# Merging the attention heads and the mLSTM of a group into one stage of 16 passes

### What is the reference?

```python
mod = (jax.nn.silu(cond) @ w_ada + b_ada)[..., None, :]
sh1, sc1, g1, sh2, sc2, g2 = jnp.split(mod, 6, axis=-1)
h = _rmsnorm(x, norm1_g) * (1 + sc1) + sh1
mq, mk, mv, mo, gates, q_lat, kv_lat, k_rope = _split_cols(h @ w_in, IN_SIZES)
hm, C_new, n_new, m_new = _mlstm_bidir(mq, mk, mv, gates..., ctx_C, ctx_n, ctx_m)   # 4 heads x 128, two directions
hm = _rmsnorm(hm, mlstm_norm_g) * jax.nn.sigmoid(mo)
ckv = _rmsnorm(kv_lat, kv_lora_g)
q = _mla_queries(q_lat, ...)                  # 8 heads, 64 + 32 rotary
k, v = _mla_keys_values(ckv, k_rope, ...)     # latent group: context keys are appended
ha = _block_attention(q, k, v)                # softmax(q k^T / sqrt(96)) v
x = x + g1 * (jnp.concatenate([hm, ha], axis=-1) @ w_out)
h2 = _rmsnorm(x, norm2_g) * (1 + sc2) + sh2
x = x + g2 * (jnp.square(jax.nn.relu(h2 @ w_mlp_up)) @ w_mlp_down)
```

### What was edited?

The heads and the mLSTM of a group become one stage. It has 16 passes, a pass being half a head (512 queries of S) or half a head's prompts (two of P), and in each pass one full mLSTM unit; `mix_order` lays down for all engines in which order steps of both stand. In S a pass has 18 key tiles; the exponential now covers 128x512, so there are 288 where there were 144, with three score banks and six buffers of exponentials, and scores run four steps ahead. Units of S that only carry state take part in the first 8 passes. PSUM is shared out anew: score banks (3 in S, 2 in P), one bank for the attention output, three for the mLSTM's outputs and updates, and the rest (1 in S, 2 in P) for decay, products, weights and transposes in turn. VectorE copies each attention output out of PSUM; its reciprocal is by ScalarE in P and in the first 8 passes of S and by VectorE in the last 8 of S. The cast of the state and the square of the output go to GpSimd, in S the copies of the turned keys and of the outputs go to VectorE, and a state update becomes two instructions. Gate rows, their state loads, and the later modulation go into the preparation; its query steps are staggered otherwise. All eight blocks of the modulation are computed by feature (2 columns a matmul), and the two gate rows are broadcast at the start of the output projection by 16 matmuls. Gains load in the input stage of each group, and `wo` of S loads after pass 8.

The diff, cut to its core ("..." stands for what is left out):

```diff
+    def shared(g, nst, nml):
+        bank = Box()
+        with ExitStack() as es:
+            bank.st = [es.enter_context(nc.psum_tensor("pst%d_%s" % (i, g), [128, 512], F32)) for i in range(nst)]
+            bank.po = es.enter_context(nc.psum_tensor("ppo_%s" % g, [128, 512], F32))
+            bank.ou = es.enter_context(nc.psum_tensor("pou_%s" % g, [128, 1536], F32))
+            ml = [es.enter_context(nc.psum_tensor("pml%d_%s" % (i, g), [128, 512], F32)) for i in range(nml)]
...
-    ps_x = layout("x", 2, 0, 4)[2][0]
-    ps_p, ps_a, ps_m = layout("p", 2, 2, 2), layout("a", 4, 0, 0), layout("m", 2, 1, 3)
+    ps_p = layout("p", 2, 2, 2)
+    ps_h = {"S": shared("s", 3, 1), "P": shared("q", 2, 2)}
...
+        J.NP = 1 if isS else 2
+        J.NE = 6 if isS else 4
+        J.K, J.LA = (18, 4) if isS else (2, 2)
...
     def prep_order(J):
         feature = [(p, b) for b in range(len(key_blocks(J))) for p in range(4)]
-        for n in range(max(len(feature), J.NK)):
+        every, lag = (2, 3) if J.isS else (1, 2)
+        rows = {0: 0, 3: 1, 6: 2, 9: 3} if J.isS else {0: 0, 2: 1, 4: 2, 6: 3}
+        n = 0
+        while n < max(len(feature), J.NK, 7 * every + lag + 1):
             if n < J.NK:
                 yield "kv", n
             if n < len(feature):
                 yield "kf", feature[n]
...
+            if n in rows:
+                yield "rows", rows[n]
+            if J.isS and n >= 3 and n % 2 and (n - 3) // 2 < 8:
+                yield "mod", (n - 3) // 2
+            n += 1
...
+    def mix_order(J):
+        def beside(p, i):
+            x, y, z = J.full_of[p], J.side_of[p], J.full_of[p - 1] if p else None
...
+            if J.isS:
+                if i == 0:
+                    if y is not None:
+                        yield "U", y
+                    if x.first:
+                        yield "kT", x
+                if i == 1 and p:
+                    yield "inv", p - 1
+                if i == 2:
+                    if z is not None:
+                        yield "e2", z
+                    if x.keeps:
+                        yield "kw", x
+                    yield "D", x
...
+                if i == 5:
+                    yield "S", x
+                if i == 6 and p:
+                    yield "hma", p - 1
...
+                if i == 8:
+                    yield "W", x
+                if i == 10 and z is not None:
+                    yield "hm", z
+                if i == 12:
+                    yield "O", x
...
+        for n in range(16 * J.K):
+            p, i = divmod(n, J.K)
+            if n + J.LA < 16 * J.K:
+                yield "st", n + J.LA
+            if i == 0:
+                yield from beside(p, i)
+            yield "pv", n
+            if i:
+                yield from beside(p, i)
+            if i == J.K - 1:
+                yield "ev", p
...
-                if b in GATES:
-                    for c in range(8):
-                        mm = pe.matmul(ps_x[:, :], lhsT=scT[:, c, k:k + 1].to_broadcast([128, 128]), rhs=w[:, c, :], start=c == 0, stop=c == 7)
+        def modulation(b):
+            ps, freed = sml.take(("ada2", b), ada_dve, "ada2", b)
+            q.wait_ge(*freed)
+            q.wait_ge(*l_wab[2 + b % 2].of(b))
+            by_feature(ps, J.wgb[b % 2]).then_inc(*ada_pe("ada2", b))
...
+        def attended(n):
+            p, h = n // J.K, n // J.K // 2
+            q.wait_ge(*at_dve.of(j, "ev", p - 1))
+            q.wait_ge(*at_act.of(j, "E", n))
+            for kt, q0, col, oc, w, fst, lst in parts(J, n):
+                mm = pe.matmul(po[:, oc:oc + w], lhsT=values(J, kt, h), rhs=J.Eb[n % J.NE][:, col:col + w], start=fst, stop=lst)
+            mm.then_inc(*at_pe(j, "pv", n))
...
+        def decays(x):
+            (pD, _), freed = ml.take((j, "D", x.u), ml_act, j, "D", x.u)
+            q.wait_ge(*freed)
...
+        def update(x):
+            C = J.Cst[x.ci][:].rearrange("p h c -> p (h c)")
+            q.wait_ge(*ml_pe.of(j, "U", x.u))
             if x.state:
...
+                dve.tensor_tensor(out=C[:, 0:387], in0=ou[:, 1024:1411], in1=Cd[:, 0:387], op=ALU.add).then_inc(*ml_dve(j, "C3", x.u))
+                dve.tensor_tensor(out=C[:, 387:516], in0=ou[:, 258:387], in1=Cd[:, 387:516], op=ALU.add).then_inc(*ml_dve(j, "C", x.u))
...
     def tensor_out(q, J):
+        for k in range(2):
+            pb, freed = big.take((j, "gbc", k), oo_act, j, "gbc", k)
+            q.wait_ge(*freed)
+            for c in range(8):
+                mm = pe.matmul(pb[:, c * 128:(c + 1) * 128], lhsT=gt[:, J.cond, k, c:c + 1].to_broadcast([128, 128]), rhs=identf[:], start=True, stop=True)
+            mm.then_inc(*oo_pe(j, "gbc", k))
```

More of the change, by code:

```diff
@@ L247, in plan @@
         J.QT = N("QT", [128, 8, 1024], BF16)
+        J.skr = N("skr", [128, J.NK], F32)
+        J.ssk = N("ssk", [128, J.NK, 8], F32)
+        if isS:
+            J.chains = [(0, 0, list(range(8)), [True] * 8), (1, 0, list(range(15, -1, -1)), [False] * 8 + [True] * 8)]
+            turns = [1, 0] * 8 + [1] * 8
+        else:
+            J.chains = [(d, s, [2 * s + d, 2 * s + 1 - d], [True] * 2) for s in range(4) for d in range(2)]
+            turns = list(range(8)) * 2
+        NCH = len(J.chains)
+        J.Cst = two("Cst", [128, 4, 129], F32, NCH)
+        J.MX = N("MX", [128, 128], BF16)
+        J.ML = N("ML", [64, 128], BF16)
+        J.GX = N("GX", [128, 128], BF16)
+        J.GL = N("GL", [64, 128], BF16)
+        J.WX = N("WX", [128, 128], BF16)
+        J.mb = N("mb", [1, 104], F32)
+        J.TS = N("TS", [128, 3, J.R], F32)
+        rows_end = B.at
         J.Tq = N("Tq", [128, 8, 64], F32)
@@ L273, in plan @@
         if isS:
-            J.chains = [(0, 0, list(range(8)), [True] * 8), (1, 0, list(range(15, -1, -1)), [False] * 8 + [True] * 8)]
-            turns = [1, 1, 0] * 4 + [1, 0] * 4 + [1] * 4
-        else:
[L277 to L280, removed]
+            J.rcp = two("rcp", [128, 512], F32, J.NP)
+            J.Dm = N("Dm", [128, 512], F32)
@@ L357, in plan @@
             x.e = J.ends.index(x.u) if x.last else None
+            x.keeps = not isS or x.next is not None
+            x.cast = x.next is not None and J.units[[y.u for y in J.units if y.ci == x.ci and y.u > x.u][0]].full
+        keeping = [x.u for x in J.units if x.keeps]
+        for x in J.units:
+            x.k = keeping.index(x.u) if x.keeps else None
+            x.above = max((u for u in keeping if u < x.u), default=-1)
+            x.shown = max((u for u in J.fulls if u <= x.u), default=-1)
+        J.keeping = keeping
+        J.full_of = [J.units[u] for u in J.fulls]
+        J.side_of = [J.units[2 * p] if isS and p < 8 else None for p in range(16)]
+        J.K, J.LA = (18, 4) if isS else (2, 2)
         B.at = keep
@@ L423, in prep_order @@
                 yield "kf", feature[n]
[L424 to L433, removed]
-        if J.isS:
-            return [[(kt, 0, 0, 512), (kt, 512, 512, 512)] for kt in range(18)]
-        return [[(2 * s + k, s * 256, (s % 2) * 512 + k * 256, 256) for s in (2 * i, 2 * i + 1) for k in range(2)] for i in range(2)]
+            if n % every == 0 and n // every < 8:
+                yield "q", n // every
@@ new lines, in prep_order, with parts @@
+            if n >= lag and (n - lag) % every == 0 and (n - lag) // every < 8:
+                yield "qT", (n - lag) // every
+            if n in rows:
[3 more added lines that the diff above has]
+            n += 1
+    def parts(J, n):
+        p, i = divmod(n, J.K)
+        if J.isS:
+            return [(i, p % 2 * 512, 0, 0, 512, i == 0, i == 17)]
+        s = 2 * (p % 2) + i
+        return [(2 * s + k, s * 256, k * 256, i * 256, 256, k == 0, k == 1) for k in range(2)]
@@ L575, in tensor_attend, with rows @@
         q.wait_ge(*l_wq.of(j))
-        for what, i in prep_order(J):
-            if what == "kv":
+        R = J.R
+        def rows(k):
+            if k == 0:
+                ps, freed = sml.take((j, "gates"), ml_dve, j, "g")
+                q.wait_ge(*freed)
+                q.wait_ge(*ml_act.of(j, "lf"))
+                pe.transpose(ps[0:R, 0:128], J.G[:, 0, :], identf[:])
+                pe.transpose(ps[0:R, 128:256], J.G[:, 1, :], identf[:]).then_inc(*ml_pe(j, "gates"))
+            elif k == 1:
+                ps, freed = sml.take((j, "ends"), ml_dve, j, "endrow")
+                q.wait_ge(*freed)
+                q.wait_ge(*ml_dve.of(j, "lastc"))
+                for e in range(2):
+                    mm = pe.transpose(ps[0:1, e * 128:e * 128 + R], J.lastc[0:R, e:e + 1], identf[0:R, 0:R])
+                mm.then_inc(*ml_pe(j, "ends"))
+            elif k == 2:
+                ps, freed = sml.take((j, "m0"), ml_dve, j, "m0")
+                q.wait_ge(*freed)
+                q.wait_ge(*ml_dve.of(j, "m"))
+                for b0, back, m0 in J.blocks:
+                    mm = pe.matmul(ps[b0:b0 + 32, 0:1], lhsT=J.mb[0:1, m0:m0 + 32], rhs=J.onesr[0:1, 0:1], start=True, stop=True)
```

(201 more changed lines are left out.)

813 lines of the change are left out of this document (387 added, 426 removed).

### What does the profiler show before the change?

The page is one execution under the profiler, slowest core; times in us unless marked ns, Lnnn a source line. Parts: engine busy times, 40 slices in busy tenths (PEclk is TensorE's granted clock), DMA queues, the critical chain, the costliest instruction groups (busy, mean ns, idle before and its releaser), DMA issues.

```text
span 1634.7 us, 18717 instructions; the slowest of 8 cores (1622.0 to 1634.7 us)
## 1 busy us (share of the span) xinstructions
PE 1210.6 (74%) x6232; PEld 567.8 (35%) x6232; DVE 609.7 (37%) x991; ACT 601.3 (37%) x1106; POOL 395.5 (24%) x308
## 2 busy tenths in 40 slices
PE   0278885678887378576999994695557856799998
PEld 0134442322222145232444442342233432344443
DVE  0113325433332467533333332314325864233333
ACT  1045544569988122212111111555492222111111
POOL 2001100100000234354333422111001336342424
PEclk9999996679999577678999997897665858899999
DMA  9951101000000754092364285100002247505602
GB/s 149 204 120 28 51 1 39 1 1 1 1 0 4 112 78 78 1 206 40 64 103 75 41 181 153 37 12 19 1 1 52 26 84 149 103 12 93 103 1 103
DMA packets 61553, 103.30 MB, mean 63 GB/s; under 512 B 12244, under 2 KB 32212, under 8 KB 61460
## 3 DMA queue, kind: packets, MB, share of 16 engines
q0 software_dynamic: 35680, 64.02, 24.1%
q1 hardware_dynamic: 25780, 38.10, 8.5%
HBM read 152.94 MB, written 11.68 MB: 101 GB/s over the span
## 4 chain that ended last, share of the span: by engine, by line
PE 61%; ACT 12%; DVE 9%; DMA 8%; issue 7%; POOL 2%; POOLq 1%; another core or an unknown queue 0%; DVEq 0%; ACTq 0%; SPq 0%
PE psm_p L798 14%; PE pbig_p L808 14%; ACT Eb_S L956 5%; PE pbig_p L511 4%; PE pbig_p L772 4%; PE pbig_a L619 3%; DMA wi_S<-w_in 3%; PE pbig_p L525 3%; PE pbig_a L640 3%; DMA waba_S<-w_ada 2%; PE psm_p L501 1%; PE pbig_p L582 1%; PE pbig_p L517 1%; PE pbig_p L597 1%; PE psm_m L694 1%
## 5 line engine op out<-in xcount | busy, mean ns | idle before, releaser
L956 ACT ACTIVATE Eb_S<-pbig_a,ssk_S 128x1024 bf16<-128x1024 f32 x144 | 156.7, 1113 | 17.6 <-PE pbig_a L640 11.1
L798 PE MATMUL psm_p<-h2T_S,wu_S 128*128 128x512 bf16 x512 | 113.3, 382 | 3.9 <-POOLq L156 3.9
L798 PE MATMUL psm_p<-h2T_P,wu_P 128*128 128x512 bf16 x512 | 113.2, 382 | 3.9 <-POOLq L156 3.9
L808 PE MATMUL pbig_p<-wd_S,ub_S 128*128 128x512 bf16 x512 | 112.4, 379 | 0.0
L808 PE MATMUL pbig_p<-wd_P,ub_P 128*128 128x512 bf16 x512 | 112.4, 379 | 0.0
L1577 POOL TENSOR_TENSOR xmid_P<-xmid_P,tmpy_P 128x1024 f32<-128x1024 f32 x32 | 75.1, 2346 | 146.3 <-DVE tmpy_P L1431 146.3
L1577 POOL TENSOR_TENSOR xmid_S<-xmid_S,tmpy_S 128x1024 f32<-128x1024 f32 x32 | 75.1, 2346 | 142.2 <-DVE tmpy_S L1431 142.2
L619 PE MATMUL pbig_a<-QT_S,KT_S 96*128 96x512 bf16 x288 | 87.1, 385 | 26.4 <-ACT Eb_S L956 21.0
L1051 ACT ACTIVATE rl_S<-psm_p 128x512 bf16<-128x512 f32 x64 | 38.2, 597 | 177.8 <-PE psm_p L798 177.8
L1051 ACT ACTIVATE rl_P<-psm_p 128x512 bf16<-128x512 f32 x64 | 38.2, 597 | 177.6 <-PE psm_p L798 177.6
L640 PE MATMUL pbig_a<-Eb_S,V_S 128*128 128x512 bf16 x288 | 86.7, 382 | 0.8 <-ACT Eb_S L956 0.8
(11 more groups left out here) (420 smaller groups left out, 2120.0 us busy)
## 6 DMA issues: line engine op xcount, KB each, us to landing
xt_S<-xs SPq DMA_DIRECT2D x16, 512.0 KB, 4.7
wabb_S<-w_ada POOLq DMA_DIRECT2D x8, 1024.0 KB, 12.7
wu_S<-w_up POOLq DMA_DIRECT2D x4, 2048.0 KB, 17.0
wd_S<-w_dn POOLq DMA_DIRECT2D x4, 2048.0 KB, 25.9
wu_P<-w_up POOLq DMA_DIRECT2D x4, 2048.0 KB, 17.0
wd_P<-w_dn POOLq DMA_DIRECT2D x4, 2048.0 KB, 26.0
wi_S<-w_in POOLq DMA_DIRECT2D x8, 684.0 KB, 40.8
wi_P<-w_in POOLq DMA_DIRECT2D x8, 684.0 KB, 23.7
```

The lines of the kernel that those rows point to most:

```text
L798: mm = pe.matmul(ps[:, :], lhsT=wu[:, c, fb * 128:(fb + 1) * 128], rhs=J.h2T[:, c, g * 512:(g + 1) * 512], start=c == 0, stop=c == 7)
L808: mm = pe.matmul(pb[:, nb * 512:(nb + 1) * 512], lhsT=ub[:, fb, tt * 128:(tt + 1) * 128], rhs=wd[:, fb, nb * 512:(nb + 1) * 512], start=fb ...
L956: act.activation(out=J.Eb[n % 2][:], in_=where[(j, "st", n)][:, :], func=AF.Exp, scale=J.ssk[:, i, h:h + 1]).then_inc(*at_act(j, "E", n))
```

### How fast was the old version?

| | |
|---|---|
| runs of the kernel, us | 1648.33 and 1746.34 (median 1697.34) |
| profiled execution, time and span, us | 1636.25; 1634.7 (core 3, the slowest) |
| spans of the 8 cores, us | 1622.0 to 1634.7 |
| mean granted TensorE clock | 0.857 to 0.873 |
| busy share: PE, PEld, DVE, ACT, POOL | 74%, 35%, 37%, 37%, 24% |
| chain that ended last, by engine | PE 61%, ACT 12%, DVE 9%, DMA 8%, issue 7% |
| preparation of S, 244 to 345 us | PE 60.27, DVE 51.42, ACT 49.29 us busy, clock 0.67 |
| preparation of P, 1113 to 1178 us | PE 34.15, DVE 29.84, ACT 31.88 us busy, clock 0.71 |
| output projection of S, 693 to 762 us | PE 42.15, DVE 27.04, POOL 37.57 us busy |
| MLP of S, 762 to 990 us; of P, 1404 to 1635 us | up: 512 matmuls of 512 columns, 113.3 us |
| group L738 of S (gate blocks of the modulation) | 64 matmuls, 21.8 us |
| last load of the mLSTM states, in the chain from 530.88 us | 17.70 us |

### Faster or slower?

Change in run time: -7.7%.

The kernel takes 1514.64 us (median; the kernel before 1646.64 us in the same comparison): ratio 0.9234, 95% interval 0.9211 to 0.9257. The profiled execution has a span of 1508.8 us (core 1) where it was 1634.7 us (core 3), 125.9 us less. Some executions of either kernel show a lower granted clock on one die and take longer: the ratio leaves them out, the medians do not, so it is not the ratio of the two medians.

The account below looks back on a forecast made before the run. S was bounded by the fuller of ScalarE and TensorE, P by VectorE and its back and forth with TensorE. From 1636 us, S saves 95, P 50, output projections add 6: about 1500 us, range 1455 to 1565.

Parts of the forecast that it names:

- ScalarE and TensorE share the limit of S: Merged stage of S: ScalarE some 193 us, TensorE more like 200 at a high clock; 14.5 us a pass, 240 in all.
- The price of the smaller exponentials: Attention of S on ScalarE: about 0.6 us per exponential of 512 columns, so 288 take 172 us.
- TensorE's recorded 229 us: Merged stage of S: TensorE's work at recorded clocks, 151 plus 103.5 less 25 for modulation; more like 200 at high clock.
- The preparation of S gets 10 to 15 us longer: Preparation of S: gate rows and eight modulation blocks enter idle time, but dependent steps make it 10 to 15 us longer.
- P saves about 50 us: Heads, rows and mLSTM of P: 160 us become 110, at about 6.3 us a pass set by VectorE; preparation level.
- Output projections 3 us longer each: Output projections of S and P: broadcasting the gates costs 3 us each.
- The way to the other side: Rival: stalled scores, passes 21 us in S, 9 in P, preparations 40 us longer, about 1680 us; chance of slower 0.03.

### Why was the prediction right, and which of its steps was wrong?

**The main cause.** The kernel got 7.7% faster (ratio 0.9234; medians 1646.6 and 1514.6 us) because in the latent group S the mLSTM now runs beside the attention's exponentials: heads, gate rows and mLSTM took 345.2 us one behind the other and take 228.0 us merged. Put back in series in the same layout, the attention alone takes 188 us and the mLSTM 204 us behind it, and the kernel takes 1672.9 us. Merged, the mLSTM adds 40 us to the attention. Of the 117 us won in this stage, 25 are the window in which the kernel before computed gate rows while every engine was nearly idle (they now hide in the preparation, which did not grow). Most of that window was a load of the mLSTM's states, issued only behind the fence:

```profile
530.88 17.70 DMA Cst_S<-st_n
548.68 1.79 DVE L1268 TENSOR_TENSOR_SCAN mb_S<-endrow_S,mb_S 1x8 f32<-1x8 f32 x12 [13.48 <-DMA Cst_S<-st_n]
```

VectorE waits 13.48 us for it. An earlier load would perhaps have won this without any merge; no run tried it. Another 7 to 12 us are the gate blocks of the modulation (with seven eighths of their matmuls left out, the kernel before takes 0.9928 of its time, and the stage is 6.8 us shorter). The 80 to 85 us that remain are the overlap, less what the new order costs the mLSTM: in series it takes 204 us, where the stage of the kernel before took 140 with the modulation in it.

**ScalarE and TensorE share the limit of S: held.** The prediction put ScalarE at 193 us, TensorE at about 200 and the stage at 240 with its tail. The stage shows 191 and 202 us busy in 228 us. The price of the smaller exponentials was read from the decay's, which also has 512 columns, 594 ns; they took 596. That TensorE's recorded 229 us would shrink when the clock stays up held as well: 0.97 over the stage where the old mLSTM had 0.73. The stage was 14.2 us a pass, start and tail included, where 14.5 and 8 us for start and tail were forecast.

**The preparation of S gets 10 to 15 us longer: wrong, it took 101.0 us after 102.3.** It carries the gate rows and eight blocks of modulation, 513 matmuls where there were 242, with TensorE busy 57 of its 101 us. That the added steps went into the waits of the old ones across engines fits this, and is argued only. Together with the stage itself S came out 118.5 us shorter, not 95.

**P saves about 50 us: this is the step that failed most.** The merged stage of P was forecast at 110 us, from VectorE's count of work (82 us) and 6.3 us a pass; it took 145.4, so P's stage saved 13.2 us and its preparation 4.8. The count of work was about right (VectorE 86 us), though its 61 us for the mLSTM come from a stretch that holds only 12 of the 16 decays. The time of a pass was not: a sum of one engine's work prices a pass only if the order lets engines overlap. In the last passes TensorE stands still for 3.4 us ahead of the transposes of a finished output, until VectorE has made it, and VectorE then stands still for 4.8 us until TensorE has computed decay and outputs. The timeline of one such pass of the changed kernel shows both (start, length, engine, line, operation; in brackets the idle time ahead and what ended it; rows between are left out):

```profile
1139.79 0.69 DVE L1515 TENSOR_TENSOR htmp_P<-pou_q,dn_P 128x512 f32<-128x512 f32 x1 [0.17 <-DVE dn_P L1510]
1144.24 0.67 DVE L1541 TENSOR_TENSOR hmtok_P<-mg_P,hs_P 128x512 bf16<-128x512 f32 x1
1144.84 0.67 DVE L1457 COPY poc_P<-ppo_q 128x512 f32<-128x512 f32 x1
1145.05 0.53 PE L884 MATMUL pmt_q<-identb,hmtok_P 128*128 128x128 bf16 x4 [3.40 <-DVE hmtok_P L1541]
1145.80 0.63 PE L829 MATMUL pml_q<-selb,GX_P 128*128 128x512 bf16 x1
1149.09 0.29 PE L865 MATMUL pou_q<-Cbs_P,qs_P 128*128 128x129 bf16 x1
1149.61 0.32 PE L866 MATMUL pou_q<-v_P,Pm_P 128*128 128x129 bf16 x1
1149.72 0.32 PE L865 MATMUL pou_q<-Cbs_P,qs_P 128*128 128x129 bf16 x1
1150.32 0.16 DVE L1506 SCALAR_TENSOR_TENSOR dn_P<-pou_q,TS_P 128x4 f32<-128x4 f32 x1 [4.81 <-PE pou_q L866]
1151.20 0.69 DVE L1515 TENSOR_TENSOR htmp_P<-pou_q,dn_P 128x512 f32<-128x512 f32 x1 [0.17 <-DVE dn_P L1510]
```

From one `htmp_P` to the next are 11.4 us. With the transposes of P moved behind the next pass's decay and outputs, and nothing else changed, TensorE waits there 5.4 us in all where it waited 27.1, the stage takes 125.6 us and the kernel 1491.4 us (ratio to the kernel before 0.9106). This step explains 20 of the 35 us by which the stage missed its forecast. Of the 15 that stay, that run shows one part: in the first 19 us of the stage TensorE is busy for 18.60 us at a granted clock of 0.50, so there its work at the low clock is the limit, and no wait. The rest was not taken apart.

With P put in series in the changed kernel it takes 1557.8 us: the merge does hide 43 us, but the units' new order costs about as much. In series the 16 units take 133 us at a clock of 0.50, where the kernel before needed about 91. One reason is in the trace of that run: TensorE waits 24.0 us ahead of its state updates until VectorE has read the outputs, and waited nothing there in the kernel before, whose updates had a PSUM tile of their own. What the rest of the new order adds was not taken apart. So P's 13.2 us are about what the gate rows took ahead of the first unit in the kernel before (9.6 us, 1227.2 to 1236.8), and a small remainder.

**The clock.** TensorE's granted clock is 0.97 to 0.99 where it is kept busy (merged stage of S, MLP), and 0.50, which is 1.2 GHz, in the mLSTM put in series, where it is busy for 52% of the time in S and 68% in P, with waits in between. The last passes of P rose from 0.63 to 0.77 with the waits gone. An order that lets TensorE wait paid twice there: of the 21 us won, 6 are TensorE's own work at the higher clock. The Trainium skill, "TensorE: Matmul & The Clock Gate", section "Wait — 56ns, not 53.3ns?", gives 106.7 ns from start to start for matmuls of 128 columns at the low clock and 55.6 ns at the high one. The traces agree: the output matmuls, of 129 columns, start 0.11 us apart in the pass above and 0.055 us apart in passes of the kernel with the transposes moved:

```profile
1142.97 0.22 PE L868 MATMUL pou_q<-Cbs_P,qs_P 128*128 128x129 bf16 x1
1143.02 0.22 PE L869 MATMUL pou_q<-v_P,Pm_P 128*128 128x129 bf16 x1
1143.08 0.22 PE L868 MATMUL pou_q<-Cbs_P,qs_P 128*128 128x129 bf16 x1
```

**Output projections 3 us longer each: held in kind.** They grew by 3.0 and 4.8 us; the broadcast of the gates in fp32 takes 6.3 us of TensorE, part of it in what was idle time.

**Not foreseen:** 9.6 us more in the input stage of P, and 6.7 us less ahead of the preparation of S (7.3 and 5.4 us on the mean of eight cores). They nearly cancel.

**The way to the other side,** in which one mLSTM bank makes every exchange stall the scores and a pass of S takes 21 us, did not come: in 228 us the exponentials wait 11.6 us in all. That three score banks and scores four steps ahead carried ScalarE over the decay's 2.1 us on TensorE is argued: no run took them away. In P, with two score banks and scores two steps ahead, something near that rival's 9 us a pass did come: 145.4 us less the 11 of the last store, over 16 passes, is 8.4. The waits that made it long were those between TensorE and VectorE told above.

The total came out near the forecast (1514.6 after 1500) partly by luck, because two terms missed in opposite ways: S gave 24 us more than said, P 32 us less.

### What carries over to other kernels?

Two stages that need different engines are worth merging when one can be cut into steps small enough to lie between those of the other; the price is then read as the larger sum of work at the full clock, if buffers let the limiting engine run some steps ahead (S: 228 us for sums of 202 and 191). Where that slack is missing, price the stage by a walk through one pass, engine by engine in program order, looking for a step that is placed ahead of independent work but needs the other engine's last result: moving one such step was worth 23 us. Moving gate rows, state loads and modulation into the preparation, a stage that already waits on itself, was free here.

### What did the runs show of the hardware?

Where matmuls with 64 rows of weights stand between matmuls with 128 rows, the weight loads are not hidden. In the decay of S at the full clock they alternate (PEld is the weight load):

```profile
361.09 0.23 PE L835 MATMUL pml_s<-ML_S,selb 64*128 64x128 bf16 x1
361.24 0.10 PEld L834 LDWEIGHTS pml_s<-MX_S,selb 128*128 128x128 bf16 x1
361.25 0.23 PE L834 MATMUL pml_s<-MX_S,selb 128*128 128x128 bf16 x1
361.41 0.09 PEld L835 LDWEIGHTS pml_s<-ML_S,selb 64*128 64x128 bf16 x1
361.41 0.23 PE L835 MATMUL pml_s<-ML_S,selb 64*128 64x128 bf16 x1
361.57 0.23 PE L834 MATMUL pml_s<-MX_S,selb 128*128 128x128 bf16 x1
```

They start 0.16 us apart, and each load begins only 0.01 us ahead of its own matmul. Outputs of 129 columns with 128 rows throughout start 0.055 us apart, and there the load begins about 0.05 us ahead, with the matmul before. Scores with 96 rows between values with 128 rows keep 0.22 us for 512 columns, as if nothing changed. Neither the way the weights are read nor the writing of two matmuls into the same columns is the reason: four matmuls that take the same kind of broadcast selector as weights, 128 rows each, also start 0.055 us apart (`L851`, from 378.71 us), and the outputs write the same columns in pairs. At 8 such matmuls a decay and 0.1 us each, the 32 decays of both groups lose about 26 us of TensorE's time, an estimate from these rows. The Trainium skill, "TensorE: Matmul & The Clock Gate", section "Step-by-step: what each phase is for", says that the next weights load while a matmul runs when the row groups do not conflict or the load goes to the background weight buffer; the rows above show a pair of shapes in which they did not.
